# Two stages of a decoder trunk rescheduled, and a recurrence whose state products are split by head parity

## Chip, cores and metric

The kernel runs on 8 cores of one Trainium2 chip as one program. Each core computes one 128-token piece of the output. The metric is device time in microseconds (us) of the slowest core; the time of a kernel is the median of its runs.

## The reference

A two-layer decoder trunk over 1024 tokens of width 1024, in float32. Layer 0 has one input projection that feeds four heads of gated linear attention (GLA), eight heads of an RWKV-7 recurrence, and a SiLU gate; layer 1 is a sliding-window softmax attention with its own gate. What matters here, cut from the reference:

```
proj = h @ w_in                                  # q, k, v of GLA, its low-rank decay, RWKV parts, gate
log_decay = log_sigmoid(g_low @ gk_up + gk_bias) / 16
# GLA:     S_t = diag(exp(g_t)) S_{t-1} + k_t^T v_t ;  o_t = q_t S_t       (chunks of 64)
o_a = o_a * rsqrt(mean(o_a * o_a) + eps) * gla_norm_w
# RWKV-7:  S = S diag(w) + (S a^T) b + v^T k ;  out = S r                  (token by token)
o = concat([o_a, o_b]) * silu(gate)
h = h + o @ w_out
```

## The kernel before

Each core gets the 1024 tokens that end with its own piece. Layer 0's output is needed only for the last 256 (the tail). The program is a series of blocks; in each, the queues of TensorE (PE), VectorE (DVE), ScalarE (ACT), GpSimd (POOL) and the sync engine (SP, which issues the DMAs) run their instructions in a written order and wait for one another on semaphores. Three blocks matter.

**project0** (about 0 to 277 us) normalises the rows and multiplies them by 30 weight tiles of 128 columns, in the order W0_ORDER. Each weight is split into a high and a low part, as float32r: ACT casts the high part (`cast`, L615), DVE makes the low part (`low`, L818), PE forms high products first and waits for the low part only before its last third (L242, L245). SP loads a weight tile once the low part two tiles earlier is made (L362), into two landing buffers. The last twelve tiles in load order are two for GLA's queries (18, 19), two for its keys (20, 21), four gates (22 to 25) and four for its values on the tail (26 to 29). The decay of GLA is made meanwhile: DVE sums its logarithms (`log_decays`), ACT exponentiates them (L726 to L728, 1024 columns each time), DVE scales queries and keys (L900) and decays far keys (L917). DVE also inverts 16 by 16 blocks (L922 to L925) in between; the `between` and `lows_after` tables set at which of its 15 rounds each of these comes. Far tokens (768 of them) enter GLA's state through raw x: PE turns the far keys, multiplies x by them (`far_sums`, L557, 16 products for each of six x tiles), ACT keeps the sums, and `far_state` (L571) multiplies them by raw value weights. The six x tiles (XF, L367) and the four value weights (WF, L369) land where the high and low input rows were, in 512-byte pieces.

**invert_chunks** (277 to 345 us) inverts the triangular factors of the 16 chunks; the change doesn't touch it.

**run_chunks** (345 to 423 us) runs the recurrence over 16 chunks of 64 tokens, as steps c = -1 to 16. In each, PE forms u = WS times state for 8 heads (L1364, 16 products with both operands in halves), ACT keeps u (L1576, even heads, then odd heads), PE forms the state's products (L1364, with KB), DVE adds them to the decayed state (L1507, even, then odd) and decays the next one (L1499). Around it PE turns v (L1396, on odd steps) and keys (L1403); ACT keeps them (`keep_v` L1588, two activations; `keep_kb` L1571); POOL makes decayed keys (L962). The last four chunks (the tail) also have outputs: `r_products` (L1464, steps 6, 8, 10, 11), `keep_r_products` (DVE), `output` (L1388, steps 13 to 16). GLA's tail chunks j = 0 to 3 run beside it: `turn_gla` and `attend_gla` (PE), `keep_gla_turn` (ACT) and `keep_attention` (DVE, the mask) in step j + 2; `products_gla` (PE) and `keep_gla` (DVE) one step later; `root_gla` (ACT, L1611), `norm_gla` (DVE, L1532), `turn_gla_output` (PE, L1454) and `gate_gla` (DVE) one step after that. So in steps 3 to 6 several GLA chunks are under way in one step. `project_gla` (L1476) multiplies the gated GLA output by the first half of the output weights, a bank of 8 products in each of steps 12, 13 and 14, once all four chunks are gated. The order within a step is that of the tuple given to `stages`.

The block after it (`mix_and_out_project`) finishes the output projection in the same PSUM banks.

## Time and profile before

| | us |
|---|---|
| median of 3 runs (lowest, highest) | 531.5 (530.94, 531.82) |
| the profiled execution | 532.87 |
| its span on the slowest core, core 5 | 531.1 |
| spans of the other cores | 524.4 to 529.7 |
| project0 from 195 us to its end: PE / DVE / ACT busy of 82.0 | 75.8 / 70.8 / 34.7 |
| run_chunks (345 to 423): PE / DVE / ACT / POOL busy of 78.0 | 66.0 / 45.6 / 47.3 / 37.5 |
| whole span: PE / DVE / ACT / POOL busy | 471.9 / 344.9 / 275.8 / 97.6 |

The profile is of one execution, on its slowest core. Busy time of PE is from modelled ends, so it contains some pipelining; idle time stands beside the operation that follows it, with what ended it.

### The profile page before, as it was taken

To read this page: it belongs to the slowest core of one execution; us is meant where nothing else is said; L and a number is where in the kernel's file an instruction comes from. 1 tells how busy PE (TensorE), PEld (TensorE's weight loads), DVE (VectorE), ACT (ScalarE), POOL (GpSimd) and SP (SyncE) were. 2 spreads that over 40 slices of the span, in tenths; PEclk is the share of its full clock that TensorE was granted. 3 is DMA by queue.
4 is the path that set the end of the run, shared out by engine and by line. 5 is a ranking of instruction groups with operands and counts; after the bars stand their busy time and mean duration, and the time that the engine had idled before them with its cause. 6 is when DMAs were issued, how large, how long until landed. Compare 5 with 4: busy or idle time off the path is not lost. (4 is left out here: it accounts for less than half of the span.)

```text
span 531.1 us, 12211 instructions; the slowest of 8 cores (524.4 to 531.1 us)
## 1 busy us (share of the span) xinstructions
PE 471.9 (89%) x5128; PEld 393.2 (74%) x5128; DVE 344.9 (65%) x680; ACT 275.8 (52%) x502; POOL 97.6 (18%) x104
## 2 busy tenths in 40 slices
PE   0989989799999999978998999778869998999995
PEld 0779667588787688978878889667756554898983
DVE  2764648893856699987965656447875276484472
ACT  3855966956858437453034555456775333123332
POOL 2301000000001430000013000065574000814501
PEclk9999999989999999989997989969999999999999
DMA  8901122121212321389300000080000096577301
GB/s 217 322 6 33 48 79 79 41 80 40 80 40 80 85 76 39 87 238 237 84 3 4 4 4 4 2 317 4 3 1 2 1 309 246 158 226 254 118 1 41
DMA packets 21831, 49.05 MB, mean 92 GB/s; under 512 B 2096, under 2 KB 13456, under 8 KB 21264
## 3 DMA queue, kind: packets, MB, share of 16 engines
q1 hardware_dynamic: 21776, 48.26, 29.6%
q8 instruction: 41, 0.67, 0.5%
q14 instruction: 14, 0.11, 0.1%
HBM read 47.73 MB, written 0.52 MB: 91 GB/s over the span
## 5 line engine op out<-in xcount | busy, mean ns | idle before, releaser
L242 PE MATMUL ps<-HNH,WH 128*128 128x256 f32 (+2 forms) x208 | 65.0, 335 | 6.5 <-ACT SG L621 3.6
L242 PE MATMUL ps<-HNL,WH 128*128 128x256 f32 (+2 forms) x208 | 63.5, 328 | 0.0
L242 PEld LDWEIGHTS ps<-HNH,WH 128*128 128x128 f32 x208 | 41.0, 197 | 15.0 <-issue 8.1
L962 POOL TENSOR_TENSOR KBG<-BK,G 64x256 f32<-64x256 f32 x60 | 37.4, 643 | 77.5 <-PE ps L1403 76.4
L233 PE MATMUL ps<-HNH,WH 128*128 128x512 f32 (+2 forms) x144 | 49.9, 346 | 0.0
L233 PE MATMUL ps<-HNL,WH 128*128 128x512 f32 (+2 forms) x144 | 48.6, 338 | 0.0
L233 PE MATMUL ps<-HNH,WL 128*128 128x512 f32 (+2 forms) x144 | 48.6, 338 | 0.0
L242 PEld LDWEIGHTS ps<-HNL,WH 128*128 128x128 f32 x208 | 41.2, 198 | 2.8
L245 PE MATMUL ps<-HNH,WL 128*128 128x256 f32 (+2 forms) x208 | 37.4, 323 | 1.0 <-DVE WL L818 1.0
L245 PEld LDWEIGHTS ps<-HNH,WL 128*128 128x128 f32 x208 | 31.5, 194 | 4.2 <-DVE WL L818 1.4
L233 PEld LDWEIGHTS ps<-HNH,WH 128*128 128x128 f32 x144 | 27.7, 192 | 4.6 <-issue 2.0
L630 ACT ACTIVATE RAW<-ps,par 128x512 f32<-128x512 f32 (+1 forms) x22 | 14.2, 648 | 31.0 <-PE ps L233 31.0
L233 PEld LDWEIGHTS ps<-HNL,WH 128*128 128x128 f32 x144 | 27.5, 191 | 2.9
L233 PEld LDWEIGHTS ps<-HNH,WL 128*128 128x128 f32 x144 | 27.6, 192 | 2.6
L1507 DVE TENSOR_TENSOR VSU<-VQ,ps 64x256 f32<-64x256 f32 x30 | 12.5, 417 | 22.3 <-PE ps L1364 22.1
L404 PE MATMUL ps<-ident,BK 128*128 128x128 f32 x64 | 10.8, 317 | 16.2 <-DVE BK L756 15.8
L386 POOL TENSOR_TENSOR WL<-SG,WH 128x1024 fp32r<-128x1024 f32 x1 | 2.4, 2386 | 120.0 <-PE ps L233 120.0
L1576 ACT ACTIVATE VSU<-ps 64x256 f32<-64x256 f32 x32 | 12.1, 379 | 20.5 <-PE ps L1364 19.9
L404 PEld LDWEIGHTS ps<-ident,BK 128*128 128x128 f32 x64 | 8.1, 159 | 18.1 <-issue 12.4
L557 PE MATMUL ps<-VQ,XF 128*128 128x256 f32 x96 | 20.9, 379 | 0.0
L1588 ACT ACTIVATE VSU<-ps 64x512 f32<-64x512 f32 x32 | 18.9, 590 | 3.2 <-PE ps L1396 2.6
L1879 POOL CAST WO1H<-BK 128x1024 fp32r<-128x1024 f32 x8 | 8.5, 1063 | 65.5 <-POOLq L1647 48.1
(314 smaller groups left out, 1166.4 us busy)
## 6 DMA issues: line engine op xcount, KB each, us to landing
WR<-in_w0t SPq DMA_DIRECT2D x15, 512.0 KB, 4.2
GV<-in_w1t SPq DMA_DIRECT2D x10, 512.0 KB, 5.1
BK<-in_x SPq DMA_DIRECT2D x8, 512.0 KB, 11.7
A<-in_w0t SPq DMA_DIRECT2D x8, 512.0 KB, 4.1
WO<-in_wout SPq DMA_DIRECT2D x1, 4096.0 KB, 14.8
BK<-in_wout SPq DMA_DIRECT2D x1, 4096.0 KB, 22.4
W1B<-in_w1t SPq DMA_DIRECT2D x8, 512.0 KB, 5.2
RAW<-in_w0t SPq DMA_DIRECT2D x6, 512.0 KB, 4.8
```

The lines of the kernel that those rows point to most:

```text
L233: last = pe.matmul(out, a, b, start=(k == 0 and i == 0), stop=(k == n - 1 and i == 2))
L242: pe.matmul(out, ah, b, start=(k == 0 and i == 0), stop=False)
L245: last = pe.matmul(out, lows(k)[0], highs(k)[1], start=False, stop=(k == n - 1))
L386: ins = pool.tensor_tensor(WL[:, n % 2], landing(n), WH[:, n % 3].bitcast(F), ALU.subtract)
L404: last = pe.transpose(PS[4 + g % 4][:, j * P:(j + 1) * P], XR[:, 2 * i + j, k * P:(k + 1) * P], ident[:])
L557: last = pe.matmul(PS[4 + k // 2][:, k % 2 * KEYS:(k % 2 + 1) * KEYS], XF[:, k, i * P:(i + 1) * P], far_keys[i], start=(i == 0 and k % 2 = ...
L630: act.activation(RAW[:, n % 2, c0 + 1:c0 + 1 + width], bank[:, 0:width], ACT.Copy, scale=mu)
L962: last = pool.tensor_tensor(KBG[d % 2][rows, :, at_half, :], BK[rows, i, :, cols(d)], G[rows, :, d:d + 1].to_broadcast([C, PAIRS, C]), ALU ...
L1507: ins = dve.tensor_tensor(of_parity(VS[(c + 1) % 2][rows], e), SD[rows], by_pair(BANK_S, rows), ALU.add)
L1576: ins = act.activation(of_parity(VU[c % 2][rows], e), by_pair(BANK_U, rows), ACT.Copy)
L1588: ins = act.activation(dst, of_parity(v, e).unsqueeze(1).to_broadcast([C, 2, PAIRS, C]), ACT.Copy)
L1879: pool.tensor_copy(high[:, k, :], raw[:, k, :]).then_inc(wo1_split, 1)
```

## The change

In project0: the six x tiles are issued after the last weight tile instead of between them, on two semaphore counts (tiles 0 and 1, tiles 2 to 5). ACT makes the first set of exponentials before it keeps key tile 21, and the second set after the first gate and the cast of tile 25. Gates are kept as raw copies, and one Silu over all four follows once the last tile is kept.

In run_chunks: GLA's chunk j starts in step 1 + 2j, its products follow one step later, root and norm two, turned output and gate three. In ACT's order the root stands behind keep_v and keep_kb; in DVE's order the state comes first and the norm after it, ahead of the next decay. Each bank of the projection is formed in two halves of four products, in steps 10 to 15, and the banks are taken in another order. The recurrence counts u's kept halves and the state's products by parity: PE forms the four even heads' products once the even half of u is kept, then the odd ones, and DVE adds each half once its own products are done.

```
--- before.py
+++ after.py
@@ -47,7 +47,7 @@
 HEAD_SCALE = 0.125
 Q_TILES = 8
 NEG = -1.0e30
-OUT_BANKS = (4, 5, 7, 0)
+OUT_BANKS = (7, 5, 4, 0)
 GATE_BANKS = (2, 3)
 EARLY_GATES = 2
 V_BANKS = (6, 7)
@@ -360,11 +360,9 @@
                 if n == at[W0_GLOW] + 2:
                     sp.wait_ge(mixed, 3 * PAIRS)
                 sp.dma_start(landing(n), w0t[W0_ORDER[n]]).then_inc(w_in[n % 2], 16)
-                t = n - at[W0_GLA + 3] - 3
-                if t >= 0:
-                    if t == 0:
-                        sp.wait_ge(tile_done, at[W0_GLA + 3] + 1)
-                    sp.dma_start(XF[:, :, t * P:(t + 1) * P], x[:, t, :].rearrange("p (k c) -> p k c", k=KT)).then_inc(x_in[t // 3], 16)
+            sp.wait_ge(tile_done, at[W0_GLA + 3] + 1)
+            for t in range(FAR):
+                sp.dma_start(XF[:, :, t * P:(t + 1) * P], x[:, t, :].rearrange("p (k c) -> p k c", k=KT)).then_inc(x_in[t > 1], 16)
             for h in range(4):
                 sp.dma_start(WF[:, :, h * P:(h + 1) * P], w0t[W0_GLA + 4 + h]).then_inc(wv_in, 16)
             sp.wait_ge(gz_done, GP)
@@ -547,8 +545,8 @@
 
             def far_sums(i):
 
-                if i % 3 == 0:
-                    pe.wait_ge(x_in[i // 3], 48)
+                if i in (0, 2):
+                    pe.wait_ge(x_in[i // 2], (32, 64)[i // 2])
                 if i:
                     pe.wait_ge(gs_kept, i + 1)
                 for k in ((6, 7, *range(6)) if i == 0 else range(KT)):
@@ -718,17 +716,22 @@
                 act.activation(l, l, ACT.Ln, bias=1.0).then_inc(gz_step, 1)
             keep(at[W0_GLA + 2], QK[:, 1, 0, :], ACT.Copy)
             cast(at[W0_GLA + 2] + 3)
-            keep(at[W0_GLA + 3], QK[:, 1, 1, :], ACT.Copy)
-            cast(at[W0_GLA + 3] + 3)
-            for j in range(GP):
+            def exponents(j):
+
                 z, l = (nrm, cum)[j], (e2, sw)[j]
                 act.wait_ge(g_rel, j + 1)
                 act.activation(l, z, ACT.Exp, scale=-1.0 / NORMALIZER)
                 act.activation(GG[:, j, :], GG[:, j, :], ACT.Exp, scale=1.0 / NORMALIZER)
                 act.activation(z, z, ACT.Exp, scale=1.0 / NORMALIZER).then_inc(g_exp, 1)
+
+            exponents(0)
+            keep(at[W0_GLA + 3], QK[:, 1, 1, :], ACT.Copy)
+            cast(at[W0_GLA + 3] + 3)
             for j in range(4):
-                gate(j)
+                keep(at[W0_GATE + j], SG[:, j, :], ACT.Copy, base=T0)
                 cast(at[W0_GATE + j] + 3)
+                if j == 0:
+                    exponents(1)
             act.wait_ge(g_scaled, 4)
             for j in range(4):
                 keep(at[W0_GLA + 4 + j], GV[:, j, :], ACT.Copy)
@@ -738,6 +741,8 @@
                     for i in range(FAR):
                         act.activation(far_keys[i], PS[4 + i // 2][:, i % 2 * KEYS:(i % 2 + 1) * KEYS], ACT.Copy,
                                        scale=rs[:, i:i + 1]).then_inc(gs_kept, 1)
+            act.wait_ge(tile_kept, W0_TILES)
+            act.activation(SG[:, 0:4, :], SG[:, 0:4, :], ACT.Silu)
             for k in range(KT):
                 if k % 2 == 0:
                     act.wait_ge(gs_prod, 2 + k // 2)
@@ -1255,7 +1260,8 @@
     R_STEPS = [TILES + i for i in (0, 2, 4, 5)]
     STAGE_STEPS = [r - 2 for r in R_STEPS[:-1]] + [R_STEPS[-1] - 1]
     LAST = TAILS - 1
-    GLA_AT = 2
+    GLA_AT = 1
+    PROJECT_AT = 10
     half_rows = (slice(0, C), slice(C, P))
 
     def buf(name, shape, dt=F):
@@ -1298,6 +1304,11 @@
             if 0 <= i < n:
                 stage(i)
 
+    def gla_of(c, later=0):
+
+        n = c - GLA_AT - later
+        return n // 2 if n % 2 == 0 else -1
+
     def r_of(c):
 
         return R_STEPS.index(c) if c in R_STEPS else -1
@@ -1368,13 +1379,13 @@
                 after(pe, "zero_state", 1)
                 after(pe, "v_kept", c + 1)
                 after(pe, "s_kept", c)
-                after(pe, "u_kept", c)
+                after(pe, "u_kept", 2 * c)
                 heads(BANK_U, lambda h: (WS[:, c, h, :], VS[c % 2][:, h]), "u_prod")
 
             def output(j):
 
                 c = NP + j
-                after(pe, "u_kept", c + 1)
+                after(pe, "u_kept", 2 * c + 2)
                 after(pe, "ar_kept", j + 1)
                 if j < TAILS - 1:
                     after(pe, "out_kept", j)
@@ -1404,10 +1415,14 @@
                 last.then_inc(s["kb_turn"], 1)
 
             def state(c):
-                after(pe, "u_kept", c + 1)
                 after(pe, "kb_kept", c + 1)
                 after(pe, "s_kept", c)
-                heads(BANK_S, lambda h: (KB[c % 2][:, h // 2, cols(h % 2)], VU[c % 2][:, h]), "s_prod")
+                for e, rows in halves():
+                    after(pe, "u_kept", 2 * c + e + 1)
+                    for q in R4:
+                        last = pe.matmul(PS[BANK_S][rows, q * C:(q + 1) * C], KB[c % 2][:, q, cols(e)], VU[c % 2][:, 2 * q + e],
+                                         start=True, stop=True)
+                    last.then_inc(s["s_prod"], 1)
 
 
             def attend_gla(j):
@@ -1467,24 +1482,25 @@
 
             def project_gla(i):
 
+                i, part = divmod(i, 2)
                 t, h = divmod(i, 2)
-                if i == 0:
+                if i == 0 and part == 0:
                     pe.wait_ge(loads_in, 16 + 16 * len(loads))
+                    after(pe, "g_gated", TAILS)
+                if i == 2:
                     after(pe, "ar_kept", TAILS)
-                    after(pe, "g_gated", TAILS)
-                for k in range(KT // 2):
+                for k in range(part * KT // 4, (part + 1) * KT // 4):
                     pe.matmul(PS[OUT_BANKS[i]][:], SG[:, k, t * P:(t + 1) * P], W[:, k, h * HB:(h + 1) * HB],
                               start=(k == 0), stop=False)
 
             for c in STEPS:
-                g, r = c - GLA_AT, r_of(c)
+                g, r = gla_of(c), r_of(c)
                 stages(((u, c, NC), (output, c - 1 - NP, TAILS), (turn_v, (c + 1) // 2 if c % 2 else -1, NC // 2),
                         (turn_kb, c + 1, NC - 1),
-                        (turn_gla_output, LAST if g - 3 == LAST else -1, TAILS),
                         (turn_gla, g, TAILS), (r_products, r if r == 2 else -1, TAILS), (state, c, NC - 1),
-                        (products_gla, g - 1, TAILS), (turn_gla_output, g - 2, LAST), (r_products, r if r != 2 else -1, TAILS),
+                        (products_gla, gla_of(c, 1), TAILS), (turn_gla_output, gla_of(c, 3), TAILS), (r_products, r if r != 2 else -1, TAILS),
                         (attend_gla, g, TAILS),
-                        (project_gla, c - NP, 2 * NT - 1)))
+                        (project_gla, c - PROJECT_AT, 2 * (2 * NT - 1))))
 
         @block.vector
         def _(dve):
@@ -1502,8 +1518,8 @@
             def state(c):
 
                 after(dve, "decayed", c + 1)
-                after(dve, "s_prod", c + 1)
                 for e, rows in halves():
+                    after(dve, "s_prod", 2 * c + e + 1)
                     ins = dve.tensor_tensor(of_parity(VS[(c + 1) % 2][rows], e), SD[rows], by_pair(BANK_S, rows), ALU.add)
                 ins.then_inc(s["s_kept"], 1)
 
@@ -1558,11 +1574,11 @@
             ins.then_inc(s["zero_state"], 1)
             dve.wait_ge(s["zero_state"], 1)
             for c in STEPS:
-                g, r = c - GLA_AT, r_of(c)
-                stages(((gate_gla, LAST if g - 3 == LAST else -1, TAILS), (norm_gla, g - 2, LAST), (state, c, NC - 1),
-                        (norm_gla, LAST if g - 2 == LAST else -1, TAILS),
+                g, r = gla_of(c), r_of(c)
+                stages(((state, c, NC - 1),
+                        (norm_gla, gla_of(c, 2), TAILS),
                         (decay, c + 1, NC - 1),
-                        (keep_r_products, r if r > 1 else -1, TAILS), (gate_gla, g - 2, LAST), (keep_gla, g - 1, TAILS),
+                        (keep_r_products, r if r > 1 else -1, TAILS), (gate_gla, gla_of(c, 3), TAILS), (keep_gla, gla_of(c, 1), TAILS),
                         (keep_output, c - 1 - NP, TAILS),                         (keep_attention, g, TAILS), (keep_r_products, r if r < 2 else -1, TAILS)))
 
         @block.scalar
@@ -1573,14 +1589,13 @@
             def keep_u(c):
                 after(act, "u_prod", c + 1)
                 for e, rows in halves():
-                    ins = act.activation(of_parity(VU[c % 2][rows], e), by_pair(BANK_U, rows), ACT.Copy)
-                ins.then_inc(s["u_kept"], 1)
+                    act.activation(of_parity(VU[c % 2][rows], e), by_pair(BANK_U, rows), ACT.Copy).then_inc(s["u_kept"], 1)
 
             def keep_v(d):
 
                 m, i = divmod(d, 2)
                 after(act, "v_turn", m + 1)
-                after(act, "s_prod", d - 1)
+                after(act, "s_prod", 2 * (d - 1))
                 after(act, "o_prod", d - 1 - NP)
                 v = by_head(BANK_V, half_rows[i])
                 for e in range(2):
@@ -1615,9 +1630,9 @@
 
             after(act, "zero_state", 1)
             for c in STEPS:
-                g = c - GLA_AT
-                stages(((keep_u, c, NC), (root_gla, g - 2, LAST), (keep_v, c + 1, NC), (keep_kb, c + 1, NC - 1),
-                        (root_gla, LAST if g - 2 == LAST else -1, TAILS),
+                g = gla_of(c)
+                stages(((keep_u, c, NC), (keep_v, c + 1, NC), (keep_kb, c + 1, NC - 1),
+                        (root_gla, gla_of(c, 2), TAILS),
                         (keep_gla_turn, g, TAILS), (stage_r, STAGE_STEPS.index(c) if c in STAGE_STEPS else -1, TAILS)))
```

## Rows read from the trace of the kernel before

**Rows 1.** Timeline of PE, end of project0: start, length, operation, count, idle before and its releaser
```profile
229.61 0.55 PE L242 MATMUL ps<-HNH,WH 128*128 128x256 f32 x1 [3.58 <-ACT SG L621]
...
244.25 0.36 PE L242 MATMUL ps<-HNH,WH 128*128 128x256 f32 x1 [1.58 <-ACT GV L621]
...
251.98 4.27 PE L557 MATMUL ps<-VQ,XF 128*128 128x256 f32 x19
```

**Rows 2.** Windows: stretch, length, engines' busy time (count), PE clock, DMA share, GB/s
```profile
229.00:234.00 5.00, 4.39 (x26) 4.42 (x27) 4.56 (x17) 2.73 (x5) 0.00 (x0) 0.66 0.88 271
242.00:244.00 2.00, 0.67 (x6) 0.47 (x4) 1.48 (x6) 1.22 (x2) 0.00 (x0) 1.00 1.21 197
248.00:250.00 2.00, 1.63 (x15) 1.42 (x13) 1.29 (x3) 2.00 (x6) 0.00 (x0) 1.00 1.17 273
```

**Rows 3.** Timeline of ACT, the cast of weight tile 28
```profile
242.78 1.06 ACT L615 ACTIVATE WH<-WR 128x1024 fp32r<-128x1024 f32 x1 [3.93 <-DMA WR<-in_w0t]
```

**Rows 4.** Timeline of DVE, GLA's scaling and low parts of weights
```profile
227.90 0.76 DVE L900 TENSOR_TENSOR VQ<-VQ,GV 128x256 f32<-128x256 f32 x2 [1.68 <-ACT GV L728]
...
235.77 1.22 DVE L818 TENSOR_TENSOR WL<-WR,WH 128x1024 fp32r<-128x1024 f32 x1
...
239.97 1.22 DVE L818 TENSOR_TENSOR WL<-RAW,WH 128x1024 fp32r<-128x1024 f32 x1
...
248.71 1.23 DVE L818 TENSOR_TENSOR WL<-RAW,WH 128x1024 fp32r<-128x1024 f32 x1 [1.77 <-ACT WH L615]
```

**Rows 5.** Groups by line: busy us, mean ns of one | idle before, releasers
```profile
L1588 ACT ACTIVATE VSU<-ps 64x512 f32<-64x512 f32 x32 | 18.9, 590 | 3.2 <-PE ps L1396 2.6 <-PE ps L1388 0.2
...
L1499 DVE TENSOR_TENSOR VQ<-VSU,G 64x256 f32<-64x256 f32 x30 | 16.6, 553 | 0.7
...
L1364 PE MATMUL ps<-VSU,WS 128*64 128x64 f32 x256 | 11.8, 238 | 8.3 <-DVE VSU L1507 7.7 <-ACT VSU L1588 0.6
...
L1571 ACT ACTIVATE KB<-ps 128x512 f32<-128x512 f32 x15 | 8.8, 588 | 0.2
```

**Rows 6.** Timeline, step 9 of the recurrence: a step without extras
```profile
390.08 0.69 PE L1364 MATMUL ps<-VSU,WS 128*64 128x64 f32 x16 [0.58 <-DVE VSU L1507]
...
390.80 0.77 ACT L1576 ACTIVATE VSU<-ps 64x256 f32<-64x256 f32 x2 [0.72 <-PE ps L1364]
...
391.71 0.69 PE L1364 MATMUL ps<-VSU,KB 128*64 128x64 f32 x16
...
392.52 0.85 DVE L1507 TENSOR_TENSOR VSU<-VQ,ps 64x256 f32<-64x256 f32 x2 [0.80 <-PE ps L1364]
...
393.63 0.69 PE L1364 MATMUL ps<-VSU,WS 128*64 128x64 f32 x16 [1.23 <-DVE VSU L1507]
```

**Rows 7.** Timeline: first u products, a bank of project_gla, the last copy of an output
```profile
347.79 1.12 PE L1364 MATMUL ps<-VSU,WS 128*64 128x64 f32 x16 [0.58 <-ACT VSU L1588]
...
403.39 3.70 PE L1476 MATMUL ps<-WO,SG 128*128 128x512 f32 x8
...
422.39 0.42 DVE L1551 COPY A<-ps 128x256 f32<-128x256 f32 x1 [0.66 <-PE ps L1388]
```

**Rows 8.** Timeline of SP's queue, the DMA of weight tile 25
```profile
221.91 0.34 SPq L362 DMA_DIRECT2D RAW<-in_w0t  x1
```

**Rows 9.** One tile's view (RAW, from 180 to 260 us): its DMAs' landing times
```profile
DMA to landing us min/median/max: 4.1/5.3/7.2
```

**Rows 10.** Timeline, GLA in steps 4, 5 and 7: root, norm, products, next products, r products
```profile
367.17 0.31 ACT L1611 ACTIVATE KTOK<-KTOK 128x128 f32<-128x128 f32 x1 [0.30 <-DVE GV L1525]
...
368.43 1.11 DVE L1532 TENSOR_SCALAR KTOK<-KTOK,small 128x128 f32<-128x128 f32 x2
...
368.67 0.43 PE L1441 MATMUL ps<-VTOK,GA 64*64 64x128 f32 x4
...
370.50 0.45 PE L1417 MATMUL ps<-VQ 64*64 64x64 f32 x8
...
381.55 1.15 PE L1464 MATMUL ps<-WS,BK 128*64 128x64 f32 x32
```

More of the change, by code:

```diff
@@ L49 @@
 NEG = -1.0e30
-OUT_BANKS = (4, 5, 7, 0)
+OUT_BANKS = (7, 5, 4, 0)
 GATE_BANKS = (2, 3)
@@ L362, in _ @@
                 sp.dma_start(landing(n), w0t[W0_ORDER[n]]).then_inc(w_in[n % 2], 16)
[L363 to L367 removed]
+            sp.wait_ge(tile_done, at[W0_GLA + 3] + 1)
+            for t in range(FAR):
+                sp.dma_start(XF[:, :, t * P:(t + 1) * P], x[:, t, :].rearrange("p (k c) -> p k c", k=KT)).then_inc(x_in[t > 1], 16)
             for h in range(4):
@@ L720, in _, with exponents @@
             cast(at[W0_GLA + 2] + 3)
-            keep(at[W0_GLA + 3], QK[:, 1, 1, :], ACT.Copy)
-            cast(at[W0_GLA + 3] + 3)
-            for j in range(GP):
+            def exponents(j):
                 z, l = (nrm, cum)[j], (e2, sw)[j]
@@ L728, in _ @@
                 act.activation(z, z, ACT.Exp, scale=1.0 / NORMALIZER).then_inc(g_exp, 1)
+            exponents(0)
+            keep(at[W0_GLA + 3], QK[:, 1, 1, :], ACT.Copy)
+            cast(at[W0_GLA + 3] + 3)
             for j in range(4):
-                gate(j)
+                keep(at[W0_GATE + j], SG[:, j, :], ACT.Copy, base=T0)
                 cast(at[W0_GATE + j] + 3)
+                if j == 0:
+                    exponents(1)
             act.wait_ge(g_scaled, 4)
@@ L740, in _ @@
                                        scale=rs[:, i:i + 1]).then_inc(gs_kept, 1)
+            act.wait_ge(tile_kept, W0_TILES)
+            act.activation(SG[:, 0:4, :], SG[:, 0:4, :], ACT.Silu)
             for k in range(KT):
@@ L1257, in run_chunks @@
     LAST = TAILS - 1
-    GLA_AT = 2
+    GLA_AT = 1
+    PROJECT_AT = 10
     half_rows = (slice(0, C), slice(C, P))
@@ L1299, in stages, with gla_of @@
                 stage(i)
+    def gla_of(c, later=0):
+        n = c - GLA_AT - later
+        return n // 2 if n % 2 == 0 else -1
     def r_of(c):
@@ L1370, in u @@
                 after(pe, "s_kept", c)
-                after(pe, "u_kept", c)
+                after(pe, "u_kept", 2 * c)
                 heads(BANK_U, lambda h: (WS[:, c, h, :], VS[c % 2][:, h]), "u_prod")
@@ L1376, in output @@
                 c = NP + j
-                after(pe, "u_kept", c + 1)
+                after(pe, "u_kept", 2 * c + 2)
                 after(pe, "ar_kept", j + 1)
@@ L1406, in state @@
             def state(c):
-                after(pe, "u_kept", c + 1)
                 after(pe, "kb_kept", c + 1)
                 after(pe, "s_kept", c)
-                heads(BANK_S, lambda h: (KB[c % 2][:, h // 2, cols(h % 2)], VU[c % 2][:, h]), "s_prod")
+                for e, rows in halves():
+                    after(pe, "u_kept", 2 * c + e + 1)
+                    for q in R4:
+                        last = pe.matmul(PS[BANK_S][rows, q * C:(q + 1) * C], KB[c % 2][:, q, cols(e)], VU[c % 2][:, 2 * q + e],
+                                         start=True, stop=True)
+                    last.then_inc(s["s_prod"], 1)
             def attend_gla(j):
@@ L1468, in project_gla @@
             def project_gla(i):
+                i, part = divmod(i, 2)
                 t, h = divmod(i, 2)
-                if i == 0:
+                if i == 0 and part == 0:
                     pe.wait_ge(loads_in, 16 + 16 * len(loads))
+                    after(pe, "g_gated", TAILS)
+                if i == 2:
                     after(pe, "ar_kept", TAILS)
-                    after(pe, "g_gated", TAILS)
-                for k in range(KT // 2):
+                for k in range(part * KT // 4, (part + 1) * KT // 4):
                     pe.matmul(PS[OUT_BANKS[i]][:], SG[:, k, t * P:(t + 1) * P], W[:, k, h * HB:(h + 1) * HB],
@@ L1575, in keep_u @@
                 for e, rows in halves():
-                    ins = act.activation(of_parity(VU[c % 2][rows], e), by_pair(BANK_U, rows), ACT.Copy)
-                ins.then_inc(s["u_kept"], 1)
+                    act.activation(of_parity(VU[c % 2][rows], e), by_pair(BANK_U, rows), ACT.Copy).then_inc(s["u_kept"], 1)
             def keep_v(d):
@@ L1582, in keep_v @@
                 after(act, "v_turn", m + 1)
-                after(act, "s_prod", d - 1)
+                after(act, "s_prod", 2 * (d - 1))
                 after(act, "o_prod", d - 1 - NP)
@@ L1617, in _ @@
             for c in STEPS:
-                g = c - GLA_AT
-                stages(((keep_u, c, NC), (root_gla, g - 2, LAST), (keep_v, c + 1, NC), (keep_kb, c + 1, NC - 1),
-                        (root_gla, LAST if g - 2 == LAST else -1, TAILS),
+                g = gla_of(c)
+                stages(((keep_u, c, NC), (keep_v, c + 1, NC), (keep_kb, c + 1, NC - 1),
+                        (root_gla, gla_of(c, 2), TAILS),
                         (keep_gla_turn, g, TAILS), (stage_r, STAGE_STEPS.index(c) if c in STAGE_STEPS else -1, TAILS)))
```

26 lines of the change are left out of this document (10 added, 16 removed).

## The prediction

> **What bounds the kernel now.** The chain of waits follows only the last few microseconds and says nothing of the two stages that the change touches, so I read the timeline of each engine there. In the first stage's end TensorE (PE) has two waits: 3.58 us ahead of the product at 229.61, ended by ScalarE (ACT) keeping a gate tile, and 1.58 us at 244.25 [rows 1]. Over the 5 us from 229, right after the first wait, the mean granted clock is 0.66, a mixture of 1.2 and 2.4 GHz [rows 2]. ACT was late the second time because its cast of a weight tile waited 3.93 us for a DMA [rows 3]. VectorE (DVE) is nearly as tight: it waited 1.68 us for ACT's exponentials at 227.90, and behind that stand the low parts of the weights at 235.77, 239.97 and 248.71 [rows 4], each of which also lets the sync queue (SP) fetch the tile after next.
>
> In the recurrence PE waits in turn with the others: of the 8.3 us idle before the u products 7.7 end with DVE's state [rows 5]. One step without extras reads as a ring [rows 6]: u products at 390.08, ACT keeps u from 390.80 (two of 0.38), state products at 391.71, DVE adds from 392.52 (two of 0.42), next u at 393.63: 3.55 us. From the first u products to the last copy of an output the loop takes 347.79 to 422.39 [rows 7].
>
> **The first stage, edit by edit.** *Gates kept raw, one Silu later.* The five activations become copies and one Silu over 1024 columns; it runs while ACT waits for the far sums and costs nothing. If that cover were gone it would cost one pass, 1.06 us as the cast [rows 3], and a table load.
>
> *Exponentials split.* The first set moves ahead of a keep that waits for PE anyway: nothing. The second moves behind the cast of the fourth tile from the end of the gates (tile 25 in load order). That tile is issued at 221.91 [rows 8]; without x ahead of it I give it the shortest landing, 4.1 us [rows 9]: 226.0. Cast 1.06, exponentials two passes of about 1.0: done at 229.1, DVE starts at 229.2 instead of 227.90. So PE's wait of 3.58 goes, since the first gate is kept ahead of the second exponentials, but DVE is 1.3 us late, and what is late next is DVE's low parts. Their DMAs follow: the tile behind the low part of 235.77 is issued at 237.0 + 1.3 = 238.3 and lands at 242.4, 0.4 before the 242.78 at which its cast starts now. PE's last tiles hang on that cast, so the far sums start 0.4 us earlier, at 251.6 instead of 251.98 [rows 1]. Bounds: DVE waited 1.77 us before its last low part [rows 4]; if the 1.3 us delay does not arise and all that wait goes, with about 1.0 us of PE behind it, the gain is 2.8. If nothing is left, 0.
>
> *The x tiles behind all weights.* Before, five of the six went between weights. Now six of 0.52 MB follow the last weight, issued when the low part of 239.97 ends, 1.3 late: 242.5, landing 246.6. SP's four value weights and small tables stand behind the six; the far state needs them 20 us later. With 273 GB/s a tile takes 1.92 us and the sixth lands at 258.1; with 197 GB/s 2.66 us and 262.6 [rows 2]. PE needs tiles three to six after 32 products of 0.215 us [rows 1], at 258.5. So this edit costs 0 to 4.1 us. The faster row is the nearer (both are of a full queue, but the later one moves only such pieces); I take 2.05 us a tile, 0.4 lost. First stage: -0.4 + 0.4 = 0.
>
> **The recurrence.** *Halves of u and state.* In a plain even step PE has only four key transposes after u. State products of the even heads can start at 0.72 + 0.38 + 0.15 = 1.25 after u, the odd half at 1.64; DVE adds 1.75 to 2.17 and 2.17 to 2.60, u follows 0.26 later at 2.86 (before 3.55). ACT's next v is ready just ahead: 0.72 + 0.77 + 1.19 = 2.68, two activations of 0.59 [rows 5]. In an odd step the v transposes hold PE until about 1.5, so 3.1. In the first step, at half clock, I count 0.8 saved.
>
> *Gated linear attention (GLA) over two steps, from step 1.* Odd step: its v turns add 0.45 ahead of the state (3.65). But the square root now follows keep_v and keep_kb on ACT: from u on 0.72 + 0.77 + 1.19 + 0.59 = 3.3, then 1.03 (367.17 to 368.20 in [rows 10]) = 4.3. DVE's normalisation waits for it with the next decay queued behind: 1.0 (its pair took 1.11 once [rows 10]), decay 1.05 (mean of one half 0.55 [rows 5]), the mask over 128 columns 0.3 with its start, so the next state is added only from 6.65 and the GLA products start at 6.85. These and the turned output take 368.67 to 370.50, 1.83, and the r products, where there are any, 1.0 [rows 10]. So an even step takes 5.2 (with r 6.3). Steps 0 to 9: 3.64 + 5.2 + 3.2 + 3.7 + 5.2 + 3.65 + 6.3 + 3.65 + 6.25 + 3.1 = 43.9 us (step 1 is mostly at half clock; step 2 has only the products). Before, the tenth step's u came 393.63 - 347.79 = 45.84 after the first [rows 6, 7]: a gain of 1.95.
>
> *The projection in six halves from step 10.* Half a bank is half of 3.70 [rows 7]: four products, 1.72 and 0.17 of issue. The first waits for the last gate in its own step, and PE is in order, so u(11) is queued behind it. From u(10): root done at 1.2 (left over from step 9), normalisation and decay until 3.25, state 4.1, decay 5.15, then keeping r (512 columns) and the gate (256) at the 0.42 of a 256-column pass [rows 6]: 6.4. PE has turned the output at 3.25 and is idle until 6.6, then 1.72. Step 10 takes 8.3. Then 5.0 (with r), 3.75, 5.05, 4.07 (output ahead), and after the last u 4.5, as one half stands ahead of the last output: 30.7 us. Before: 422.39 - 393.63 = 28.76. Loss 1.9, so the recurrence nets 0 without the clock.
>
> *The clock.* PE's 3.35 us idle in step 10 is near the 3.58 after which the clock fell [rows 1, 2]. That fall cost (1 - 0.66) times 5 us, 1.7, of which 0.1 lay in the wait itself. Bounds: 0, and 3.2 for a stretch twice as long. I take 1.6. Bank order (7, 5, 4, 0) only frees the r bank longer: nothing.
>
> TensorE's rule in the Trainium skill, "TensorE: Matmul & The Clock Gate", section "A second HAM failure mode: psum-queue depth-cycling", speaks against more of the change: many short waits between groups of products are enough to let the clock swing. By row it did not after the 1.58 us wait at 244.25, whose product took 0.36 us [rows 1]; by the rule the short waits for late low parts would count too, which is part of the third rival.
>
> **Sum.** 0 + 0 + 1.6 = +1.6 us on the profiled 532.87 us (531.1 of span), which is itself 1.4 above the median 531.5 of the runs. I apply the difference to the median: **533.1 us**, slower. The measurement can tell about 0.2%, 1.06 us.
>
> **Rivals.**
> - *No clock drop (no change).* The wait in step 10 is a little shorter than the one seen, so 1.6 falls away: 531.5 (530.5 to 532.5). For: 1.58 us did nothing; against: 3.35 is near 3.58.
> - *Faster: DVE's chain is shorter than I have it.* Place: normalisation, decay and mask between ACT's root and the next state, in four GLA pairs. If a decay takes 0.42 a half as the adds do, and the normalisation 0.67, each pair gives 0.5 us back, 2.6 with step 10, whose wait is then under 3 us, so that the 1.6 of the clock goes too: 528.9. If weight 25 also lands early enough that DVE isn't late, up to 2.8 of the first stage comes with it: 526.1. It decides once the DVE segment is at about 1.85 us instead of 2.35. For: the adds are passes of the same size and take 0.42; against: the mean of the decay's halves is 0.55 over the whole loop. From 525.5 to 530.4, centre 528.5.
> - *Much slower: x too late.* At 197 GB/s the far sums stop for 4.1 us, and the pauses between weight tiles or that stop add a slow clock: 533.1 + 3 = 536, to 538. For: 197 stands in a row of the same stretch; against: 273 is nearer in time. Three weight tiles stand between the late low parts; if each lost the 1.6 that the one after 229.61 lost, that would be some 4 us too, with a little hidden by their waits. This is the case that the rule of the Trainium skill named above points to.
>
> **How the numbers follow.** Forecast 0.34 (own range 532.1 to 535), no clock drop 0.24, shorter chain 0.32, x too late 0.10. Range 528.3 to 535.8: it leaves out the lower part of the faster case (0.11) and most of the last (0.08). Faster 0.32; within 0.2% 0.26 (with a little of the forecast's lower end); slower 0.42.
>
> **What would show it.** First stage: no PE wait near 226 to 229, DVE's first GLA scaling near 229, far sums from about 251.6, and a wait before the third tile of them if x is late. Plain steps 2.9 and 3.1 us; GLA even steps above 5, with DVE's normalisation waiting for ACT's root; in step 10 a PE wait above 3 us ended by DVE's gate, and a clock of 0.5 behind it. I am wrong if even GLA steps are near 4 us, or if the first half of the projection starts without a wait.

## The result and the profile after

Changed 538.31 us (median of 9 runs, 534.45 to 547.81), before 532.3 (9 runs, 530.94 to 535.57); ratio 1.0072, 95% interval 1.0039 to 1.0105: **slower by 0.72%, about 3.8 us** (forecast: 1.6). Ratios here compare executions without a die at a lowered clock (three of the nine changed ones had one), and a run with hardly any of them has no ratio. The profiled execution took 536.55 us, 534.8 of span on core 0; the other cores 528.0 to 532.8.

The page of the changed kernel (columns as before: busy, mean ns, idle before and its releaser):

```profile
PE 474.3 (89%) x5128; PEld 393.0 (73%) x5128; DVE 343.1 (64%) x680; ACT 275.9 (52%) x503; POOL 98.8 (18%) x104
...
L242 PE MATMUL ps<-HNH,WH 128*128 128x256 f32 (+2 forms) x208 | 64.2, 332 | 2.3 <-ACT SG L619 0.8
...
L245 PE MATMUL ps<-HNH,WL 128*128 128x256 f32 (+2 forms) x208 | 37.7, 324 | 6.1 <-DVE WL L823 6.1
...
L555 PE MATMUL ps<-VQ,XF 128*128 128x256 f32 x96 | 21.2, 381 | 1.2 <-DMA XF<-in_x 1.2
```

PE's wait of 3.58 us for ACT's gate is gone as forecast (0.8 us is left on this core); in its place stand 6.1 us for DVE's low parts and 1.2 us for x. The timeline of project0 on core 0 shows each (answering [rows 1, 3, 4, 8]):

```profile
227.20 1.06 ACT L613 ACTIVATE WH<-RAW 128x1024 fp32r<-128x1024 f32 x1 [2.71 <-DMA RAW<-in_w0t]
228.17 1.04 ACT L723 ACTIVATE GV<-GV 128x1024 f32<-128x1024 f32 x1
...
230.39 0.76 DVE L905 TENSOR_TENSOR VQ<-VQ,GV 128x256 f32<-128x256 f32 x2 [3.26 <-ACT GV L725]
...
234.74 1.22 PE L245 MATMUL ps<-HNH,WL 128*128 128x256 f32 x8 [1.92 <-DVE WL L823]
...
239.53 1.22 PE L245 MATMUL ps<-HNH,WL 128*128 128x256 f32 x8 [1.67 <-DVE WL L823]
...
243.71 0.33 SPq L362 DMA_DIRECT2D RAW<-in_w0t  x1
244.08 11.49 SPq L365 DMA_DIRECT2D XF<-in_x  x6
...
248.92 1.06 ACT L613 ACTIVATE WH<-RAW 128x1024 fp32r<-128x1024 f32 x1 [4.41 <-DMA RAW<-in_w0t]
...
253.34 7.14 PE L555 MATMUL ps<-VQ,XF 128*128 128x256 f32 x32
261.66 8.69 PE L555 MATMUL ps<-VQ,XF 128*128 128x256 f32 x39 [1.18 <-DMA XF<-in_x]
```

Read it from the top: the cast waits for its DMA, the second exponentials (228.17) stand behind it, DVE's scaling waits 3.26 us for them, and every low part after it is late. Below, the last weight (243.71) has six x tiles right behind it, and PE waits for the third to sixth after 32 products. The windows answer [rows 2]:

```profile
229.00:234.00 5.00, 2.97 (x23) 2.59 (x22) 3.20 (x15) 2.75 (x6) 0.00 (x0) 1.00 0.00 0
234.00:239.00 5.00, 3.13 (x24) 2.93 (x24) 4.90 (x8) 0.80 (x1) 0.00 (x0) 1.00 0.37 107
239.00:244.00 5.00, 3.41 (x26) 3.21 (x27) 4.90 (x10) 1.35 (x3) 0.00 (x0) 1.00 0.35 105
```

The granted clock is 1.00 where it was 0.66, and still nothing is won: DVE is busy 4.90 of 5 us and sets the pace. That clock holds on seven of the eight cores. On core 1 it fell to 0.50 from 234.9 to 238.3, behind the same wait for a low part (1.92 us on both cores):

```profile
235.00:237.00 2.00, 2.00 (x11) 2.00 (x11) 2.00 (x2) 0.00 (x0) 0.00 (x0) 0.50 0.61 238
```

The timeline of the recurrence, core 0 (answering [rows 6, 7, 10]; L1375 is u, L1423 the state, L1523 DVE's add, L1493 the projection):

```profile
358.76 0.39 PE L1423 MATMUL ps<-VSU,KB 128*64 128x64 f32 x4 [2.82 <-issue]
...
366.12 0.69 PE L1375 MATMUL ps<-VSU,WS 128*64 128x64 f32 x16 [0.38 <-DVE VSU L1523]
...
368.28 0.44 PE L1456 MATMUL ps<-VTOK,GA 64*64 64x128 f32 x4
...
370.10 0.69 PE L1375 MATMUL ps<-VSU,WS 128*64 128x64 f32 x16
...
374.39 0.17 DVE L1546 RECIPROCAL small<-small 128x2 f32<-128x2 f32 x1 [0.55 <-ACT small L1629]
374.60 0.48 DVE L1548 TENSOR_SCALAR KTOK<-KTOK,small 128x128 f32<-128x128 f32 x2
374.99 0.85 DVE L1515 TENSOR_TENSOR VQ<-VSU,G 64x256 f32<-64x256 f32 x2
...
387.96 0.64 PE L1375 MATMUL ps<-VSU,WS 128*64 128x64 f32 x16
389.55 0.97 PE L1423 MATMUL ps<-VSU,KB 128*64 128x64 f32 x16
390.34 0.85 DVE L1523 TENSOR_TENSOR VSU<-VQ,ps 64x256 f32<-64x256 f32 x2 [0.91 <-PE ps L1423]
391.45 0.69 PE L1375 MATMUL ps<-VSU,WS 128*64 128x64 f32 x16 [0.93 <-DVE VSU L1523]
...
397.70 3.40 PE L1493 MATMUL ps<-WO,SG 128*128 128x512 f32 x4 [2.77 <-DVE SG L1555]
401.03 0.69 PE L1375 MATMUL ps<-VSU,WS 128*64 128x64 f32 x16
```

An even GLA step runs from 366.12 to 370.10, 3.98 us; a plain one from 387.96 to 391.45, 3.49; step 10 from 391.45 to 401.03, 9.58, with PE idle 2.77 us and then four products in 3.40 us at half clock:

```profile
398.00:400.00 2.00, 2.00 (x3) 0.84 (x3) 0.00 (x0) 0.00 (x0) 0.00 (x0) 0.50 0.00 0
```

**Where the time went**, as means over the eight cores, in us. The first stage counts from ACT's keep of key tile 21 to the start of `far_state`, its last group of products ("last product" below); a step goes from one u to the next:

| | before | forecast | changed |
|---|---|---|---|
| DVE's first scaling | 7.59 | +1.3 | 8.91 |
| far sums start | 31.1 | -0.4 | 31.3 |
| last product of the stage (start of `far_state`) | 51.9 | 0 | 53.7 |
| steps 0 to 9 | 45.2 | -1.95 | 43.0 |
| step 10 to the last copy | 28.8 | +3.5 | 33.2 |

That makes +1.8 in the first stage and +2.2 in the recurrence, 4.0 against the 3.8 measured. Each column is one execution, and the split is no sharper than executions scatter. In six other traces below that have this stage as before, the far sums start at 30.3 to 30.7 and the stage ends at 51.1 to 51.5; in three that have the loop as before, it takes 74.3 to 75.1 us, where the trace of before has 74.0. Against the means with before, 51.4 and 74.6, the two losses are 2.3 and 1.6.

### The profile page after: what moved, and what is told of

The parts are those of the page before. It is cut to its first block and busy times, and to the rows that moved or that the text cites. A ratio compares the mean times of both kernels' runs of the same rounds, so it can differ in the third digit from the quotient of the medians.

```text
span 534.8 us, 12212 instructions; the slowest of 8 cores (528.0 to 534.8 us)
## 1 busy us (share of the span) xinstructions
PE 474.3 (89%) x5128; PEld 393.0 (73%) x5128; DVE 343.1 (64%) x680; ACT 275.9 (52%) x503; POOL 98.8 (18%) x104
## 5 line engine op out<-in xcount | busy, mean ns | idle before, releaser
L967 POOL TENSOR_TENSOR KBG<-BK,G 64x256 f32<-64x256 f32 x60 | 38.7, 663 | 76.0 <-PE ps L1414 74.8
L245 PEld LDWEIGHTS ps<-HNH,WL 128*128 128x128 f32 x208 | 31.3, 193 | 10.1 <-DVE WL L823 7.4
L628 ACT ACTIVATE RAW<-ps,par 128x512 f32<-128x512 f32 (+1 forms) x22 | 14.2, 648 | 31.1 <-PE ps L233 31.1
L1523 DVE TENSOR_TENSOR VSU<-VQ,ps 64x256 f32<-64x256 f32 x30 | 12.6, 419 | 26.5 <-PE ps L1423 26.3
L555 PEld LDWEIGHTS ps<-VQ,XF 128*128 128x128 f32 x96 | 18.1, 190 | 4.0 <-DMA XF<-in_x 1.6
```

The source lines that it names most:

```text
L245: last = pe.matmul(out, lows(k)[0], highs(k)[1], start=False, stop=(k == n - 1))
L555: last = pe.matmul(PS[4 + k // 2][:, k % 2 * KEYS:(k % 2 + 1) * KEYS], XF[:, k, i * P:(i + 1) * P], far_keys[i], start=(i == 0 and k % 2 = ...
L628: act.activation(RAW[:, n % 2, c0 + 1:c0 + 1 + width], bank[:, 0:width], ACT.Copy, scale=mu)
L967: last = pool.tensor_tensor(KBG[d % 2][rows, :, at_half, :], BK[rows, i, :, cols(d)], G[rows, :, d:d + 1].to_broadcast([C, PAIRS, C]), ALU ...
L1523: ins = dve.tensor_tensor(of_parity(VS[(c + 1) % 2][rows], e), SD[rows], by_pair(BANK_S, rows), ALU.add)
```

## The experiments

### One stage at a time

`e1_front` is the kernel before with the diff's edits to project0 alone, `e2_loop` with those to run_chunks and OUT_BANKS alone.

> The kernel before with project0's part of the change alone: x tiles behind all weights, exponentials split, gates kept raw and one Silu. Theory A (the loss has two places; x arrives late and VectorE is late): far_state starts 1.7 us later on the mean of the cores, 20.8 us between the first far sum and far_state become 22.4, time +0.3% (533.2 us). Rival B (all of the loss is the wait of step 10 in the recurrence, and the far sums' wait is hidden by what follows): the ratio is 1.000.

Measured: ratio 1.0037 (1.0006 to 1.0068). Far sums 31.4, last product 54.2, as theory A has it and somewhat later; PE waited 0.28 to 2.90 us for x on every core.

> The kernel before with the recurrence's part of the change alone (parity, linear attention over two steps, projection in halves from step 10), project0 as before. Theory A: +2.2 us (ratio 1.004), step 10 again 8.1 to 9.9 us with a clock of 0.5 behind its wait. Rival B: +3.8 us, all of the loss (1.007).

Measured: ratio 1.0009 (0.9982 to 1.0036); the loop 75.6 us against 74.0. Step 10 took 8.1 to 9.9. So the first stage's loss is shown in time, where the forecast had zero. The recurrence's loss stands in the trace alone: the interval holds 1 and ends below theory A's 1.004.

### The first stage: x and exponentials apart

`e12_xorder` is the kernel before with the diff's first two edits to project0 (x tiles), `e11_exps` with the last two (exponentials, gates).

> The kernel before with the order of the x tiles alone changed: all six behind the last weight tile. Theory A (the third tile is late because all six are issued behind the weights, a wait of 0.5 to 2.7 us in the changed kernel, there with VectorE late as well): VectorE's scaling 7.6 us after the keep of the last key tile as before; far sums 0.5 to 1.5 us earlier than the 31.1 us of before, as the weights no longer share the queue; TensorE waits for x 0.3 to 2 us ahead of the third tile; the last product of the stage within 1 us of the 51.9 us of before. Rival B (the whole 1.7 us that the stage lost is that order): last product 1.5 us or more later than before.

Measured in one trace: scaling 7.59, far sums 30.5, last product 51.9 as before. On five cores PE waits 0.37 to 1.33 us for x, here core 6:

```profile
258.33 3.94 PE L555 MATMUL ps<-VQ,XF 128*128 128x256 f32 x17 [1.33 <-DMA XF<-in_x]
```

The end is theory A's. That the weights come earlier is not shown, as 30.5 lies within the 30.3 to 30.7 of the traces with the order unchanged. By their ends the x order alone costs 0 to 0.5 us.

> The kernel before with the exponentials' split and the raw gates alone, as in the change, x tiles between the weights. Theory A (the second set stands behind a cast that waits for its DMA, and VectorE with it): scaling 8.5 to 9.5 us after the keep, TensorE's wait for ScalarE's gate gone, but waits for VectorE's low parts in its place; far sums 0 to 1.5 us later than 31.1, no wait for x. Rival B (the split is worth what it frees on TensorE): far sums 1 us or more earlier than before.

Measured in one trace: scaling 11.0, far sums 33.6, last product 54.4, 2.5 us later than before: more than expected. Against theory A, PE's wait for ACT's gate did not go either: 1.84 to 3.31 us on the eight cores, each with a fall of the granted clock to 0.50. With an x tile ahead of it in the queue the cast waits longer, and DVE and that gate with it (core 0):

```profile
229.05 1.06 ACT L615 ACTIVATE WH<-RAW 128x1024 fp32r<-128x1024 f32 x1 [4.56 <-DMA RAW<-in_w0t]
...
232.52 0.35 PE L242 MATMUL ps<-HNH,WH 128*128 128x256 f32 x1 [2.70 <-ACT SG L621]
```

So the place of the second exponentials is what costs. The x order may soften it: with both, the stage ends at 53.7 to 54.2 in three traces, against 54.4 here.

`e7a_exps` is the first stage of `e11_exps` with the exponentials one line up. Its recurrence is the changed one with the projection from step 11 (`e5_loop11` below, which is its "twin").

```
             for j in range(4):
                 keep(at[W0_GATE + j], SG[:, j, :], ACT.Copy, base=T0)
-                cast(at[W0_GATE + j] + 3)
                 if j == 0:
                     exponents(1)
+                cast(at[W0_GATE + j] + 3)
```

> The twin with parity, and in the first stage the exponentials split as in the change, but the second set ahead of the cast of the tile behind the first gate instead of behind it; gates raw with one Silu later; the x tiles between the weights as in the kernel before. Theory A (VectorE was late because the second exponentials stood behind a cast that waited 2.7 us for its DMA): VectorE's first scaling starts about 4.5 to 5.5 us after ScalarE's keep of the last key tile instead of 7.6 before and about 9 changed; TensorE's wait of 3.6 us ahead of the gate tiles goes; the far sums start 1 to 3 us earlier, ratio 0.993, from 0.989 to 0.998. Rival B (the weight tiles' DMAs, not ScalarE or VectorE, set when the last tiles come): the far sums start within 0.5 us of the kernel before and the time is that of the twin.

Measured: ratio 0.9905 (0.9858 to 0.9952), of which the recurrence alone has 0.9959. Scaling 5.94, far sums 29.2, last product 50.0: 1.9 us earlier than in the trace of before, 1.4 earlier than the mean of the traces with that stage. In the timeline of its core 0 the same cast still waits, but nobody hangs on it:

```profile
226.73 0.76 DVE L907 TENSOR_TENSOR VQ<-VQ,GV 128x256 f32<-128x256 f32 x2
...
228.71 1.06 ACT L615 ACTIVATE WH<-RAW 128x1024 fp32r<-128x1024 f32 x1 [2.65 <-DMA RAW<-in_w0t]
```

### The projection, one step later

`e4_project11` is the changed kernel with one number changed; `e5_loop11` is this recurrence behind the first stage of before.

```
-    PROJECT_AT = 10
+    PROJECT_AT = 11
```

> The changed kernel with the first half of the projection in step 11 instead of step 10, so that the last half stands behind the last output in step 16. Theory A: step 10 falls from 9.2 to about 4.1 us and the clock stays up, 1.5 us come back at the end: -3.5 us against the changed kernel, ratio about 1.000 against before. Rival B: the wait for the last gate only moves into step 11 and the time stays at 1.007.

Measured: ratio 1.0000 (0.9976 to 1.0024). Step 10 took 4.03 to 4.07 us on all cores at a granted clock of 1.00; the loop 70.7. The first stage still ended 1.8 us late. So starting the projection in step 10, with its wait and the clock behind it, is worth about the 3.8 us that the change lost.

> The first stage of the kernel before with the changed recurrence, its projection from step 11 instead of 10. Theory A (the stage costs about 1.7 us of the slower time and the half projection in step 10 the rest; what is left of the recurrence gains): step 10 near 4.0 us, first u to last copy near 70.7 us, against 74.0 before; of that gain one half projection is paid again behind the loop, about 1.9 us. So 1 to 2 us below the kernel before: ratio 0.997, from 0.994 to 1.000. Rival B (the recurrence itself is not faster, only its end moved): ratio 1.000 or above.

Measured: ratio 0.9959 (0.9916 to 1.0002), the loop 71.0 us. Theory A's value, but the interval just holds 1.

### Parity

`e3_parity` is the kernel before with the halves of u and state alone.

> The kernel before with the parity alone: u's halves counted, state products and adds by parity; the order of everything else as before. Theory A: in plain steps 0.4 (odd) and 0.7 us (even) are saved, nothing in steps 3 to 6, where PE waits for the linear attention's mask, and nothing in 12 to 14, which the projection fills: -3.2 us, ratio 0.994. Rival B: the extra wait in the middle of the state's products and ScalarE's keep_v hold the next u anyway: ratio 1.000.

Measured: ratio 0.9998 (0.9975 to 1.0021); plain steps 3.53 to 3.54 us. Nothing was saved. Its timeline, step 9, core 0:

```profile
392.32 0.69 PE L1364 MATMUL ps<-VSU,WS 128*64 128x64 f32 x16 [0.93 <-DVE VSU L1511]
...
393.43 0.60 PE L1403 MATMUL ps<-ident,KBG 128*128 128x128 f32 x4
...
393.96 0.91 PE L1412 MATMUL ps<-VSU,KB 128*64 128x64 f32 x15
...
394.74 0.85 DVE L1511 TENSOR_TENSOR VSU<-VQ,ps 64x256 f32<-64x256 f32 x2 [1.07 <-PE ps L1412]
```

The state starts 1.64 us after u, as in [rows 6] (1.63): the transposes of v and keys hold PE until then. And DVE adds 0.78 us after the state's start, where it added 0.81 after the whole, since the products now take 0.91 instead of 0.69. `e9_order` asks whether that is their order alone:

```
-                heads(BANK_S, ..., "s_prod")
+                for e, rows in halves():
+                    for q in R4:
+                        last = pe.matmul(PS[BANK_S][rows, ...], ...)
+                last.then_inc(s["s_prod"], 1)
```

> The kernel before with one thing changed: the state's eight products in the order even heads, then odd heads, still behind the whole of u and with one signal. Theory A (products that write the same half of the partitions don't overlap, alternating ones do): the sixteen passes take 0.9 us instead of 0.69, VectorE's adds follow their start by 1.0 to 1.1 us instead of 0.81, and a plain step takes 3.7 to 3.8 us instead of 3.55. Rival B (the order costs nothing, the even half was late for another reason): 0.69, 0.81 and 3.55 as before.

Measured in one trace, core 0:

```profile
389.57 0.92 PE L1412 MATMUL ps<-VSU,KB 128*64 128x64 f32 x16
...
390.60 0.85 DVE L1511 TENSOR_TENSOR VSU<-VQ,ps 64x256 f32<-64x256 f32 x2 [2.25 <-PE ps L1412]
```

0.92 us, the add 1.03 us behind the start, plain steps 3.82. The order costs 0.27 us a step, and the earlier add of the even half wins just that back. `e6_noparity11` is `e5_loop11` without parity:

> The same kernel without the split by parity: u is kept whole, the state's products alternate between even and odd heads as before, one signal for all of them. Theory A (in an odd step the turns of v and of the keys hold TensorE until the whole of u is kept, and products of one parity in a row take 0.91 us for sixteen passes where alternating ones take 0.69, so that the even half is no earlier than the whole was): plain steps 3.53 to 3.55, the loop within 0.5 us of its twin with parity, ratio to the kernel before within 0.002 of the twin's. Rival B (parity does save, and its gain is hidden elsewhere in the run with parity alone): the plain steps with parity are shorter by 0.3 us or more, and this run is 2 us or more slower than its twin.

Measured: ratio 0.9888 (0.9764 to 1.0013, from three executions). Plain steps are 3.50 us against 3.49, as A says, but steps 11 and 13 take 5.10 against 5.38, where the add waits for the end of the products. The loop took 68.9 us against 71.0, four times A's 0.5; most of that difference stands in steps 1 and 2, next.

### Stalls in steps 1 and 2

On five cores of the changed kernel PE stops in the middle of the state's sixteen passes (358.76 above: the last four come after 2.82 us that the profile calls issue). The 4 MB load of the output weights runs beside it:

```profile
356.00:358.00 2.00, 0.00 (x0) 0.00 (x0) 0.36 (x1) 1.13 (x2) 1.75 (x3) 1.00 0.92 385
```

`e8_wo_late` is `e5_loop11` with the load later:

```
+            after(sp, "s_kept", 4)
             for dst, src in loads:
                 sp.dma_start(dst[:], src).then_inc(loads_in, 16)
```

> The changed recurrence with parity, projection from step 11, first stage of before; one thing more: the 4 MB load of the output weights is issued not at the head of the recurrence but once the state of step 3 is kept. Theory A (TensorE's stalls of 0.4 to 2.8 us in the middle of a group of products in steps 1 and 2 come from that load, which runs beside them): steps 1 and 2 take 3.97 and 3.62 us on all or nearly all cores (with the early load seven of eight had a stall), and a stall, if any, stands in steps 4 to 8. Rival B (the stalls belong to the first pass through this code, whatever is loaded): steps 1 and 2 vary as before, 0.5 to 2.5 us above 7.6 together on most cores.

Measured in one trace: steps 1 and 2 took 3.97 and 3.62 us on all eight cores, without a stall; one of 0.47 us stands in step 7 of core 1. Then the same line in the changed kernel and in the one before:

> The changed kernel with that load late and nothing else. Theory A: steps 1 and 2 3.97 and 3.62 us on all cores instead of 1.95 us more in the mean; about 2 us below the changed kernel: ratio 1.003, from 1.000 to 1.007. Rival B: stalls and ratio as changed, 1.007.

> The kernel before with that load late and nothing else. Theory A: steps 1 and 2 3.55 us each on all cores instead of 0.95 us more in the mean; ratio 0.998, from 0.995 to 1.000. Were the stalls as long in both kernels once they come, the changed kernel would lose only their number. Rival B: stalls stay, ratio 1.000.

Neither has a ratio. On no core of either does an issue stall above 0.4 us stand in the recurrence, but theory A's step times did not come in either: step 1 took 5.55 and 5.83 us on two cores of the first and 4.87 to 5.30 on four of the second, at half clock for most of it, and step 2 of the second 3.89 to 5.06 on three. Counted over the whole recurrence of all kernels:

| | cores with such a stall |
|---|---|
| parity, load early (6 kernels) | 22 of 48 |
| no parity, load early (7 kernels) | 0 of 56 |
| parity, load late (2 kernels) | 1 of 16 |
| no parity, load late (2 kernels) | 1 of 16 |

In the changed kernel the stalls sum to 7.25 us over eight cores, 0.9 in the mean. The split by parity is not needed for one, as the last row shows (0.92 us in step 7 of `e13_best_wo`, below). And what the product reads does not matter: all 22 early stalls stand before the 133rd product from the first u, which is a state's product in five kernels and one of GLA's in `e3_parity`; both late ones stand before the 504th.

What PE waits for no row of an engine names, but the record of DMA packets does. Beside the load there is a queue that the profile calls instruction. It brings packets of 16 KB; the changed kernel's core 0 has one between 356.00 and 357.50, inside its stall (queue, kind: packets, MB, share of 16 engines):

```profile
q1 hardware_dynamic: 20, 0.66, 103.9%
q8 instruction: 1, 0.02, 3.9%
```

That packet ends at 357.30 and PE goes on at 358.76, 1.46 us later. The same holds on all 48 cores of the first row: PE never starts that product less than 1.0 us after the end of such a packet. It stops (above 0.25 us) on the 25 cores where the product before ended at most 1.1 us after the packet, and on none of the 23 where that was 1.4 or more. With the load late the packet ends 3.5 us or more ahead of the product in the kernels with parity, and the two late stalls end 1.49 and 1.28 us behind such a packet. The reading that fits all of these is that PE waits for the next piece of its own program, which comes late while the load runs. The kernels without parity fit too, as their packets end at least 1.5 us ahead of the 133rd product; why they come earlier there no run tests.

### What beats both

`e10_best`: the recurrence without parity, projection from step 11, and the first stage of `e7a_exps`.

> The changed recurrence without the split by parity and with the projection from step 11, and the first stage with the second exponentials ahead of the cast, x tiles between the weights. Theory A (the two gains lie in different stages and add): loop 68.7 us from the first u to the last copy against 74.0 before, about 1.9 us of it paid again behind the loop; far sums 1.5 to 2 us earlier. 4.5 to 5.5 us below the kernel before: ratio 0.990, from 0.986 to 0.994. Rival B (what the first stage gains is given back ahead of the recurrence): ratio 0.993 or above.

Measured: 526.79 us against 530.76, ratio 0.9924 (0.9899 to 0.9950), **faster by 0.76%**. Far sums at 29.0, the loop 69.1 us. Three cores have a step 1 of 5.3 to 6.15 us. `e13_best_wo` adds the late load:

> The best combination so far (recurrence without parity, projection from step 11, second exponentials ahead of the cast, x between the weights) with the load of the output weights issued once the state of step 3 is kept. Theory A (the stalls in steps 1 and 2 come from that load): steps 1 and 2 take 3.98 and 3.62 us on all cores, where three of eight had 1.3 to 2.2 us more; the slowest core is nearly always one with a stall, so 1 to 2 us less: ratio 0.989, from 0.985 to 0.993. Rival B (the slowest core is slow for other reasons): ratio 0.992 as without it.

Measured: ratio 0.9945 (0.9907 to 0.9983), no better, and theory A fell: step 1 still took 6.15 us on three cores. The windows say why, core 1 and, in the second fence, core 0, where the step took 3.98:

```profile
343.00:345.00 2.00, 1.55 (x19) 1.47 (x20) 1.44 (x3) 0.38 (x2) 1.08 (x3) 0.50 0.00 0
345.00:347.00 2.00, 2.00 (x13) 1.67 (x14) 0.00 (x0) 1.71 (x4) 0.60 (x2) 0.50 0.00 0
```

```profile
343.00:345.00 2.00, 0.99 (x19) 0.96 (x20) 1.91 (x4) 1.00 (x3) 1.94 (x4) 1.00 0.00 0
345.00:347.00 2.00, 2.00 (x41) 1.76 (x41) 0.12 (x1) 1.95 (x5) 1.86 (x4) 1.00 0.00 0
```

The granted clock is 0.50 on the one and 1.00 on the other, with no DMA on either. I had taken a slow clock for the load's stalls, and step 1 of `e14_changed_wo` and `e15_before_wo` is the same case.

## Why the prediction was wrong, point by point

**The forecast's side was right, its size not: 1.6 us where 3.8 came.** The step that failed is the first stage's sum, -0.4 + 0.4 = 0: the stage lost 1.8 us (2.3 against the mean of the traces with it unchanged). The recurrence, forecast at +1.6 with the clock, came at 2.2 (1.6 against such a mean).

*The exponentials (-0.4; seen +0.2 with x, +2.5 alone).* DVE was late by 1.32 us, as forecast. What failed is "the far sums start 0.4 us earlier". It lets PE's last tiles hang on the DMA and the cast of tile 28 and charges nothing for the late DVE. That needs the 1.77 us that DVE waited before its last low part [rows 4], which is the slack of core 5 alone. In the trace of before that low part starts 26.3 to 29.0 us after the keep; on cores 0 and 4 at 26.3, directly behind DVE's own work, as here on core 0:

```profile
247.91 1.23 DVE L818 TENSOR_TENSOR WL<-RAW,WH 128x1024 fp32r<-128x1024 f32 x1
```

There is no slack on them, and a late DVE is a late stage. One core was read for eight. In the changed kernel DVE waits 0.3 us or less before that low part on seven of the eight cores.

*x behind the weights (0.4 taken, 0 to 4.1 allowed; seen 0.6 to 2.7, mean 1.3).* The mechanism was right and the term too small; as idle time it is 1.3 of the 1.8 us, though with DVE in time the same order costs 0 to 0.5 (`e12_xorder`). The last weight took 3.6 to 5.2 us to land over the eight cores, mean 4.1, as taken [rows 9]. What was too short is the tiles' pace: from that landing (on core 0 at 248.9, where ACT's cast starts) to the sixth x (261.6, where PE goes on) a tile took 2.1 to 2.5 us, mean 2.2, where I took 2.05, so the sixth came about 1 us later.

*Parity (0.44 and 0.69 a plain step; seen 0.02 to 0.07).* Failed twice: I halved the products' time without asking what their order does to it, and in odd steps PE's transposes end no earlier.

*GLA (odd 3.65, even 5.2 and 6.3; seen 4.0, 4.0 and 4.97).* My chain for DVE was too long: reciprocal and norm took 0.69 us (374.39 to 375.08) where I took 1.0, the decay 0.85 where I took 1.05. That is the place and size of the rival "DVE's chain is shorter", and it did win: steps 0 to 9 gained 2.2 us in spite of 0.9 us of stalls that no step of the forecast had. That this is near the forecast's 1.95 is luck: steps 4, 6 and 8 were 3.8 us shorter than forecast together, the other seven 2.9 longer. The rival did not decide, since the shorter wait in step 10, 2.77 us instead of 3.35, still let the clock fall on six cores, and its first-stage half needed an early weight, for which ACT waited 2.71 us.

*Step 10 and the clock (8.3 + 1.6; seen 8.1 to 9.9, mean 9.15).* Right in place and near in size. PE waited 2.77 or 2.78 us on every core; on six the clock then stood at half and the four products took 2.75 to 3.75 us, on two it stayed and they took 1.95. Step 10 took 8.13 us on those two, so the clock cost 1.0 us of it in the mean, and 0.3 more in step 11: 1.3 where I took 1.6.

*The later steps (5.0, 3.75, 5.05, 4.07, 4.5; seen 5.7, 4.1, 5.4, 4.2, 4.7).* Each somewhat too short; 0.28 of steps 11 and 13 is the products' order.

The rival "no clock drop" holds on those two cores. "Much slower" had its x wait, and its clock on one core: in project0 the waits for low parts (1.92, 1.67 and 1.06 us on core 0) left the granted clock at 1.00 on seven cores, and on core 1 it fell to 0.50 behind the first. The rule of the Trainium skill cited there ("TensorE: Matmul & The Clock Gate", "A second HAM failure mode: psum-queue depth-cycling") would have had it swing. This trace agrees on core 1 alone.

## What to carry to other kernels

Slack has to be read on every core before an edit is charged to it: a chain that waits on the slowest core may be tight on the others. A difference of half a microsecond in a stage needs more than one trace of each kernel. An instruction put behind one that waits for a DMA inherits that wait and passes it on to every engine downstream; the same instruction one place earlier turned a loss of 2.5 us into a gain of 1.9 (3.0 and 1.4 against the mean of the traces with the stage unchanged). Before a group of products is split, ask what their order did for them, and what else holds the engine at the moment the half is ready.

## What was not expected of the hardware

- Sixteen passes of the state that alternate between the two halves of the output's partitions took 0.69 us; in the order of one half and then the other 0.91 to 0.92.
- The same waits were followed by different clocks: 2.77 us in step 10 by half clock on six cores and full clock on two, 1.92 us in project0 by half clock on one and full clock on seven. Step 1 of `e13_best_wo` ran at 0.50 on some cores and 1.00 on others.
- PE stopped for up to 2.82 us inside a group of products, with the load early always before the same product of its program, and went on 1.3 to 1.5 us after a 16 KB packet on the queue that the profile calls instruction (1.0 us in one short stop). With the 4 MB load beside it this packet came late.
